# A hybrid decoder layer on eight cores: reordered rounds, and the sample's state scaled on ScalarE

**Profile.** The page is one execution under the profiler, slowest core; times in us unless marked ns, Lnnn a source line. Parts: engine busy times, 40 slices in busy tenths (PEclk is TensorE's granted clock), DMA queues, the critical chain, the costliest instruction groups (busy, mean ns, idle before and its releaser), DMA issues.

```text
span 935.8 us, 15198 instructions; the slowest of 8 cores (917.6 to 935.8 us)
## 1 busy us (share of the span) xinstructions
PE 821.4 (88%) x4804; PEld 414.1 (44%) x4804; DVE 420.2 (45%) x632; ACT 296.3 (32%) x614; POOL 364.5 (39%) x454
## 2 busy tenths in 40 slices
PE   0498648895989989779998999999999999999995
PEld 0443424453454455434444444444455555554442
DVE  1175356886688987776551422133322222221111
ACT  2252534454357557233323311123121111110111
POOL 3112524676567876635332541134411111002232
PEclk9898879999899999789999999999999999999998
DMA  8999594569455236789979498746554444401332
GB/s 176 167 167 202 82 223 70 110 127 189 100 129 182 75 107 147 141 244 238 240 186 163 81 163 151 136 131 207 157 91 68 68 69 68 68 1 46 114 111 90
DMA packets 80798, 123.68 MB, mean 132 GB/s; under 512 B 44353, under 2 KB 44481, under 8 KB 80082
## 3 DMA queue, kind: packets, MB, share of 16 engines
q0 software_dynamic: 20528, 49.82, 34.0%
q1 hardware_dynamic: 60194, 72.90, 27.8%
HBM read 139.86 MB, written 22.81 MB: 174 GB/s over the span
## 4 chain that ended last, share of the span: by engine, by line
PE 60%; DMA 19%; DVE 9%; issue 5%; POOL 3%; ACT 2%; SPq 1%; DVEq 0%; POOLq 0%; ACTq 0%
PE pp L459 39%; PE pp L624 17%; DMA xa<-xp 5%; DMA wI<-w_in 4%; DMA oabT<-oab 3%; PE pp L490 2%; DMA ktok<-kf 2%; DVE Pi L1101 2%; DMA x1d<-xr 2%; DVE xa L1031 1%; DMA Gbc<-s 1%; DVE Sst L1147 1%; DMA o_vp<-Pi 1%; ACT junk L719 1%; DMA o_ss<-Gbc 1%
## 5 line engine op out<-in xcount | busy, mean ns | idle before, releaser
L459 PE MATMUL pp<-hT,qk 128*128 128x512 bf16 x880 | 199.5, 382 | 2.6 <-DVE Gbc L1245 1.7
L459 PEld LDWEIGHTS pp<-hT,qk 128*128 128x128 bf16 x880 | 85.2, 98 | 101.1 <-issue 6.6
L719 ACT ACTIVATE junk<-pp 128x128 bf16<-128x128 f32 (+2 forms) x103 | 53.7, 522 | 220.5 <-PE pp L624 134.0
L459 PE MATMUL pp<-wI,hT 128*128 128x512 bf16 x512 | 118.0, 385 | 5.6 <-DVE qk L1118 2.3
L1209 DVE SCALAR_TENSOR_TENSOR mt<-pp,rm,Gbc 128x1024 f32<-128x1024 f32 x33 | 41.3, 1250 | 116.7 <-POOL rm L1412 116.7
L1515 POOL TENSOR_TENSOR xr<-mt,xr 128x1024 f32<-128x1024 f32 x33 | 80.4, 2438 | 33.4 <-DVE mt L1209 28.6
L1254 DVE TENSOR_TENSOR wI<-Pi,pp 128x512 bf16<-128x512 f32 x45 | 30.9, 687 | 125.0 <-ACT Pi L883 125.0
L459 PE MATMUL pp<-wO,oabT 128*128 128x512 bf16 x272 | 70.2, 418 | 17.1 <-DMA oabT<-oab 13.1
L459 PEld LDWEIGHTS pp<-wI,hT 128*128 128x128 bf16 x512 | 50.3, 99 | 69.2 <-issue 13.2
L1254 DVE TENSOR_TENSOR wI<-Pb,pp 128x512 bf16<-128x512 f32 x43 | 29.5, 687 | 106.7 <-ACT Pb L883 106.7
L883 ACT ACTIVATE Pi<-pp 128x512 f32<-128x512 f32 (+1 forms) x55 | 29.7, 540 | 128.6 <-PE pp L459 128.6
(11 more groups left out here) (257 smaller groups left out, 1253.2 us busy)
## 6 DMA issues: line engine op xcount, KB each, us to landing
x1d<-xr SPq DMA_DIRECT2D x17, 512.0 KB, 4.9
xr<-x1d SPq DMA_DIRECT2D x17, 512.0 KB, 3.8
qk<-w_gate POOLq DMA_DIRECT2D x33, 256.0 KB, 6.0
xa<-xp SPq DMA_DIRECT2D x16, 512.0 KB, 19.8
xr<-xp SPq DMA_DIRECT2D x16, 512.0 KB, 5.5
xa<-x1d SPq DMA_DIRECT2D x16, 512.0 KB, 5.2
yp<-xr SPq DMA_DIRECT2D x16, 512.0 KB, 2.7
qk<-w_up POOLq DMA_DIRECT2D x22, 256.0 KB, 7.0
```

The costliest lines, as they stand in the source:

```text
L459: i_ = e.matmul(out, lhsT=lhs(kc), rhs=rhs(kc), start=(kc == 0), stop=(kc == 7))
L719: e.activation(out=junk[:, 0:n], in_=src, func=AF.Square, scale=scale, accum_out=acc).then_inc(*out_ev[0].at(out_ev[1]))
```

**Starting point.**

| what | us |
|---|---|
| median of 3 runs (933.3 to 1041.87) | 933.8 |
| the profiled execution's own time | 937.39 |
| its span on the slowest core | 935.8 |
| spans of the eight cores | 917.6 to 935.8 |
| granted TensorE clock, die 0 / die 1 | 0.963 / 0.961 |
| TensorE busy | 821.4 (88%) |
| VectorE busy | 420.2 (45%) |
| GpSimd busy | 364.5 (39%) |
| ScalarE busy | 296.3 (32%) |

**Task.**

```python
mod = (silu(c) @ w_ada + b_ada)[:, None, :]
sh1, sc1, g1, sh2, sc2, g2 = split(mod, 6)
h = rmsnorm(x, norm_pre_mix) * (1.0 + sc1) + sh1
zq, zf, zi, zg, zu, zv = split(h @ w_in, ...)         # D 1024, six parts of 512
f = lb + (1 - lb) * sigmoid(zf);  k = 1 - f;  v = zi  # 4 heads of 128 x 128
S_t = diag(f_t) S_{t-1} + k_t v_t^T;  o_t = S_t^T q_t # S starts at 0 (prompt), at state_hgrn (sample)
oa = rmsnorm(o, gnorm_w) * silu(zg)
vn = layernorm(gelu(zv), ln_g, ln_b)                  # its last rows are an output
ob = gelu(zu) * (tril(w_s) @ vn + b_s)                # in chunks of 128 tokens
x = x + g1 * rmsnorm(concat(oa, ob) @ w_out, norm_post_mix)
h2 = rmsnorm(x, norm_pre_ffn) * (1.0 + sc2) + sh2
x = x + g2 * rmsnorm((silu(h2 @ w_gate) * (h2 @ w_up)) @ w_down, norm_post_ffn)
# outputs: x of prompt and sample, the final S of both, the last normalised value rows of both
```

**Modification.** The loads, transposes and stores of SyncE are issued in another order in each round; B0's scaling, shifting and transposes move from round 20 to round 21, behind the masked keys; the row gate_spread(0) is made earlier in round 9; the store of the prompt's value rows moves from round 20 to the end of round 19; tile 0's output projection and what hangs on it move one or two units down in REST; GpSimd's norm_rstd of B0 stands behind value_rstd; and the scaling of the sample's state by PLS goes from one VectorE instruction a sequence to four ScalarE activations (one for each head). The diff:

```diff
@@ -47,7 +47,7 @@
 REST = [u for u in UNITS[16:] if u[0] == 0]
 SEQ_AT = {R: list(range(4 * (R - 21), 4 * (R - 20))) for R in range(21, 25)}
 AFTER_UNIT = {0: [("biasS",), ("sc", 0), ("spt", 0)], 1: [("o", 0)], 3: [("gs", 1)], 4: [("gs", 2)],
-              6: [("wo", 0)], 10: [("gs", 3)], 11: [("tS", "S2", 0), ("tS", "S2", 1)]}
+              7: [("wo", 0)], 10: [("gs", 3)], 13: [("tS", "S2", 0), ("tS", "S2", 1)]}
 WD_AT = {n: [3 + n] for n in range(19)}
 UP_FIRST = {20: 8, 23: 16, 24: 20}
 UP_LAST = {19: 5, 22: 14, 23: 18, 24: 22}
@@ -129,10 +129,12 @@
         out += seqs[0:1]
         if v is not None:
             out.append(("zv", v))
+        if R == 9:
+            out.append(("gs", 0))
         if m is not None:
             out += [("ds", m), ("o", m)]
         if R == 9:
-            out += [("gs", 0), ("q",) + gh]
+            out.append(("q",) + gh)
         out += trc
         if x is not None and R < 10:
             out.append(("wo", x))
@@ -358,7 +360,7 @@
         e_o = Ev("pe_o", TO); e_osq = Ev("act_osq", [(i, h) for i in TO for h in range(4)]); e_po = Ev("pool_ro", TO); e_on = Ev("dve_on", TO)
         l_oT = Ev("ld_oabT", TO, 16)
         e_s0b = Ev("act_s0bf", range(NSAMP)); e_oi = Ev("pe_oi", range(NSAMP)); e_km = Ev("dve_ktm", range(NSAMP))
-        e_sds = Ev("pe_sds", range(NSAMP)); e_sn1 = Ev("dve_sn1", range(NSAMP)); e_sn2 = Ev("dve_sn2", range(NSAMP)); e_oic = Ev("act_oi", [0])
+        e_sds = Ev("pe_sds", range(NSAMP)); e_sn1 = Ev("act_sn1", range(NSAMP)); e_sn2 = Ev("dve_sn2", range(NSAMP)); e_oic = Ev("act_oi", [0])
 
         e_wo = Ev("pe_out", TO); e_dn = Ev("pe_down", YO[:-1] + ["half", YO[-1]])
         xseq_n = [("m", i) for i in TO] + [("d", i) for i in YO]
@@ -852,6 +854,13 @@
                 else:
                     e.wait_ge(*e_zu.by(0))
                 e.activation(out=s0bf[j % 2], in_=s0slot[j % 4], func=AF.Copy).then_inc(*e_s0b.at(j))
+                if j == 0:
+                    e.wait_ge(*e_PK.by((0, 0)))
+                e.wait_ge(*e_s0b.by(j))
+                for h in range(4):
+                    part = s0slot[j % 4][:, h * 128:(h + 1) * 128]
+                    i_ = e.activation(out=part, in_=part, func=AF.Copy, scale=PLS[:, h * 16 + j:h * 16 + j + 1])
+                i_.then_inc(*e_sn1.at(j))
 
             def gate_wide(n):
                 e.wait_ge(*md_done(2 if n == 1 else 5))
@@ -927,6 +936,8 @@
                 if v is not None:
                     spatial_values(v)
                     key_factor(*gh)
+                if R == 9:
+                    gate_spread(0)
                 if m is not None:
                     output_squares(m)
                 if s in NORM_OF_SLOT:
@@ -934,8 +945,6 @@
                         modulate(NORM_OF_SLOT[s], c)
                 if m is not None:
                     state_copy(m)
-                if R == 9:
-                    gate_spread(0)
                 if x is not None and R < EARLY:
                     out_square("m", x)
                 if R == 21:
@@ -979,15 +988,16 @@
                     gate_spread(1)
                 elif n == 4:
                     gate_spread(2)
-                elif n == 6:
+                elif n == 7:
                     out_square("m", 0)
                 elif n == 8:
                     norm_squares(("C", 0))
                 elif n == 9:
                     gate_wide(3)
-                    norm_squares("S2")
                 elif n == 10:
                     gate_spread(3)
+                elif n == 11:
+                    norm_squares("S2")
             for n, i in enumerate(DOWN[0]):
                 out_square("d", i)
                 if n - 1 in PAIR_AT:
@@ -1236,10 +1246,6 @@
                 if j + 1 < NSAMP:
                     mask_keys(j + 1)
                 slot = s0slot[j % 4]
-                e.wait_ge(*l_s0[j % 4].by(j // 4))
-                e.wait_ge(*e_s0b.by(j))
-                e.tensor_tensor(out=slot.rearrange("p (h v) -> p h v", h=4), in0=slot.rearrange("p (h v) -> p h v", h=4),
-                                in1=bc(PLS[:, j:j + 1], [[16, 4], [0, 128]]), op=ALU.mult).then_inc(*e_sn1.at(j))
                 e.wait_ge(*e_sn1.by(j))
                 e.wait_ge(*e_sds.by(j))
                 e.tensor_tensor(out=slot, in0=slot, in1=bank(b_of("seq", j)), op=ALU.add).then_inc(*e_sn2.at(j))
@@ -1303,8 +1309,10 @@
                     e.tensor_scalar(out=wO[:, 0:4 * D], in0=wO[:, 0:4 * D], scalar1=gnh[:, 0:1], scalar2=None, op0=ALU.mult).then_inc(*e_suD.at("gw"))
                 if R == 21:
                     mask_keys(0)
+                    value_rows(0)
+                    scale(("B", 0))
+                    shift(("B", 0))
                     product(units[0])
-                    value_rows(0)
                 for j in seqs[0:1]:
                     sequence(j)
                 if m is not None:
@@ -1341,9 +1349,6 @@
                     if r == 1 and s in NORM_OF_SLOT:
                         scale(NORM_OF_SLOT[s], range(2))
                     normed_values(v)
-                    if R == 20:
-                        scale(("B", 0))
-                        shift(("B", 0))
                     if R == 18:
                         sample_gain("S1")
                     for q in QUARTERS_AT.get(R, ()):
@@ -1359,14 +1364,14 @@
                     mixed(0)
                 if n == 2:
                     gated_outputs(0)
-                if n == 7:
+                if n == 8:
                     post_norm("m", 0)
                 if n == 9:
                     scale(("C", 0))
                     shift(("C", 0))
-                if n == 10:
+                if n == 12:
                     scale("S2")
-                if n == 11:
+                if n == 13:
                     sample_gain("S2")
             for n, i in enumerate(DOWN[0]):
                 post_norm("d", i)
@@ -1604,11 +1609,12 @@
                     keys(R - 6)
                 if R == 20:
                     keys(0)
-                    norm_rstd(("B", 0))
-                    blocks_upto(UP_FIRST[R])
                 if v is not None:
                     value_rstd(v)
                     value_gain(v)
+                if R == 20:
+                    norm_rstd(("B", 0))
+                    blocks_upto(UP_FIRST[R])
                 if x is not None:
                     residual("m", x)
                 if R == 21:
@@ -1635,14 +1641,14 @@
                     gated_mix(0)
                 if n == 1:
                     output_rstd(0)
-                if n == 6:
+                if n == 7:
                     out_rstd("m", 0)
                     residual("m", 0)
                 if n == 8:
                     norm_rstd(("C", 0))
-                if n == 9:
+                if n == 11:
                     norm_rstd("S2")
-                if n == 11:
+                if n == 13:
                     sample_shift("S2")
                 for j in WD_AT.get(n, ()):
                     if j == 14:
@@ -1745,9 +1751,6 @@
             load_group("2")
             for R in ROUNDS:
                 s, r, v, gh, m, x = of_round(R)
-                if R == 20:
-                    e.wait_ge(*e_vr.by(16))
-                    e.dma_start(out=o_vp, in_=vrows[16][:]).then_inc(*s_v.at(16))
                 if R == 21:
                     e.wait_ge(*e_vr.by(0))
                     e.dma_start(out=o_vs, in_=vrows[0][:]).then_inc(*s_v.at(0))
@@ -1762,20 +1765,25 @@
                 if R == 20:
                     load_s0(0)
                     load_s0(1)
+                if R < 20:
+                    if m is not None:
+                        mixed_transposed(m)
+                    keys_transposed(R - 6)
                 if x is not None and x > 1:
                     e.wait_ge(*x1_stored(x - 1))
                     load_x("x", x + 1 if x < 16 else 0)
                 for j in SEQ_AT.get(R, [])[0:1]:
                     store_s0(j)
-                if m is not None:
+                if m is not None and R >= 20:
                     mixed_transposed(m)
-                if R < 23:
+                if 20 <= R < 23:
                     keys_transposed(R - 6)
                 if r == 3 and R > 8 and s + 1 in NORM_OF_SLOT:
                     e.wait_ge(*e_trc.by((NORM_OF_SLOT[s], 7)))
                     load_group(NORM_OF_SLOT[s + 1])
                 if R == 20:
                     keys_transposed(0)
+                if R == 21:
                     pair_transposed(("B", 0))
                     load_pair(("B", 1))
                 for j in SEQ_AT.get(R, [])[1:2]:
@@ -1783,6 +1791,9 @@
                 if R == 19:
                     e.wait_ge(*e_trc.by(("A", 7)))
                     load_pair(("B", 0))
+                if R == 19:
+                    e.wait_ge(*e_vr.by(16))
+                    e.dma_start(out=o_vp, in_=vrows[16][:]).then_inc(*s_v.at(16))
                 if x is not None:
                     store_x1(x)
                 for j in SEQ_AT.get(R, [])[2:4]:
```

**After the run.** The kernel needs nearly the same time, 0.48% less.

| | before | changed |
|---|---|---|
| median, first measurement (20 runs each) | 933.08 us | 929.88 us |
| ratio | | 0.9952 [0.9931, 0.9974] |
| median, second measurement (16 and 7 runs) | 935.56 us | 929.68 us |
| ratio | | 0.9942 [0.9914, 0.9970] |
| the profiled execution's time / span | 937.39 / 935.8 us | 936.03 / 934.4 us |

The medians are of all runs; the ratios leave out runs in which one die ran long at a lower clock, and the comparison of spans by clock further down leaves out executions over 960 us.

A forecast was written before the change was run, and what follows sets the result against it. TensorE, busy 88% of the span, was taken to bound the kernel. Savings summed to 14 to 16 us, more than half given back: likeliest about 15 off, about 9 given back, 928 us, range 916 to 938.

The forecast's parts named there:

- about 15 us taken off: Whole kernel: waits removed before 515 us and at the last sample unit's row, summed to 14 to 16 us off.
- about 9 given back: Rounds 21 and on: sequence 2 and B1's transposes some 8 to 10 us late, giving back more than half.
- The gate row of round 9 sent first: Round 9: TensorE waited 4.06 us for the row ScalarE copies behind the squares; sent first, about 3 us return.
- The transposes of the mixed outputs issued ahead of the wait for x1's store: Before round 20: TensorE waited 9.55 us for a transpose behind a 14.91 us store; only about 5 us return.
- The store of the prompt's value rows one round earlier: Round 20: the store held VectorE's reciprocal for 4.14 us; one round earlier, about 2.5 us come back.
- The sample's output projection one unit later: Sample's output projection: issued one unit later, it saves its 2.75 us wait.
- The scaling of the sample's state on ScalarE: Sequences: VectorE loses sixteen 0.68 us multiplications, ScalarE gains some 1.1 us a sequence between silus; 1 to 3 us saved.
- The first pair of group B (B0) moved into round 21: Round 21: B1's loads follow B0, ScalarE stands at B1's squares, sequence 2 comes some 8 to 10 us late.
- 1 us gained at the masked keys: Round 21: the 4.00 us wait for masked keys goes, but a product still waits for B0's 8 us; 1 counted.
- 406, as forecast: SyncE's queue, round 21: B1's loads, issued at 394.92 before, come at about 406 and land near 413.
- The product that waits behind B0: Round 21: the product freeing the next unit's banks still waits for B0's 8 us of scaling and shifting.

The follow-up runs named there:

- early parts: Kernel before with only round 9's gate row made earlier and rounds 8 to 19's transposes issued ahead of the wait for x1's store: 934.35 us, ratio 0.9954.

**Why the prediction was right, and which of its steps missed.**

The forecast was 928 us against 933.8, as about 15 us taken off and about 9 given back. The time is 929.88 us (933.08 before, ratio 0.9952), and the main part of it is right: the early waits give back, and moving B0 takes most of it again. That the number came out so near is in part luck: two of the savings counted in did not stay, and a gain of 2.4 us that no term stood for came in. Term by term, by the median of eight cores (a stretch runs from one mark in TensorE's work to the next):

- The gate row of round 9 sent first, about 3 us: the stretch with it, from the state step of tile 1 to the first output projection, went from 21.5 to 18.8 us. Right.
- The transposes of the mixed outputs issued ahead of the wait for x1's store, about 5 us: the rounds from there to round 20 went from 199.7 to 194.1 us. Right; in a second execution the gain was 9.1 us. With these two parts alone the kernel took 0.9954 of the time before, and its trace gave 8.4 us.
- The store of the prompt's value rows one round earlier, about 2.5 us: this step failed. The saving came where it was looked for: VectorE's wait at the reciprocal (2.7 to 5.7 us on the eight cores before) went on four cores and is 0.5 to 2.0 us on the others, and TensorE's wait for VectorE behind it fell from 3.6 to 0.8 us. But it did not stay. TensorE has come to wait in the same round for the transposed mixed outputs, 2.5 to 8.4 us on every core of the changed kernel, at most 0.9 us before, and the stretch from round 20 to sequence 0 grew from 29.4 to 32.4 us. The prediction had put that loss at nothing. The lines below show why it came.
- The sample's output projection one unit later, 2.75 us: failed. The wait was 1.8 to 3.6 us on the eight cores before and is 1.1 to 3.0 us after. TensorE came one unit later, and the transpose came later too: 18.6 us from issue to landing in the core profiled, 15.4 before. Units behind it wait another 2.5 us in all for VectorE's product (0.4 before). The stretch from round 22 to the sample's bias matmul, ahead of it, did get 2.4 us shorter (75.6 to 73.2); no term stood for that, and its cause was not found.
- The scaling of the sample's state on ScalarE, 1 to 3 us (its four activations take 1.28 us a sequence, 1.1 was counted): with it put back on VectorE the kernel took 1.0014 [0.9959, 1.0069] of the time before, where the changed kernel took 0.9942 [0.9914, 0.9970], and the trace had 2.3 us more from sequence 0 to the bias matmul. Plausible in size, not settled.
- The first pair of group B (B0) moved into round 21, 8 to 10 us lost as the loads of the next pair (B1) come late, and 1 us gained at the masked keys: the loss was as named. ScalarE, in order, stood at B1's squares, TensorE waited 10.2 to 12.1 us for sequence 2's state on all eight cores, and the stretch from sequence 0 to round 22 grew from 20.6 to 28.5 us. B1's loads left 19.3 us behind the start of round 21's first unit (367.12 to 386.38 us); 406, as forecast, is 19.5 us behind its start at 386.5 before. The product that waits behind B0 was named too (TensorE waits 3.53 us for it here, 2.1 to 3.5 us on the eight cores, and 5.71 us in the kernel with B0 moved alone).

The main cause of the outcome: the order of SyncE's queue and the gate row give 8 to 12 us before round 20, and moving B0 behind the masked keys (8 us), with 2.5 to 3 us lost in round 20, gives most of it back. Moved alone it made the kernel 1.0104 [1.0060, 1.0149] of the time before; put back in the changed kernel it left 0.9881 [0.9796, 0.9966], with the wait for the state down from 10.2 to 12.1 us to at most 2.8 us. Sending B1's loads ahead of the other transposes, with B0 still late, brought 5 of the 8 us back in the trace (28.5 to 23.7 us) and none in the time, 0.9956 [0.9924, 0.9987]. A kernel in which B1's squares stand further down in ScalarE's own order, behind sequence 2, was not run.

The failed step, round 20. TensorE's wait for VectorE, before (core 2) and after (core 6):

```profile
377.16 1.73 PE L588 MATMUL pp<-ident,Gs 128*128 128x128 f32 x7 [4.64 <-DVE mt L1209]
```

```profile
349.65 1.06 PE L590 MATMUL pp<-ident,Gs 128*128 128x128 f32 x8 [0.47 <-DVE mt L1219]
```

And the transfers while the round's transpose of the mixed outputs was under way, before the change (378 to 383 us, core 2) and after it (350.5 to 361.2 us, core 6), by queue (packets, MB, share of 16 engines) and by issue (us to landing):

```profile
q1 hardware_dynamic: 2134, 0.58, 58.4%
q0 software_dynamic: 61, 0.10, 15.5%
...
oabT<-oab SPq DMA_TRANSPOSE x1, 3.4
```

```profile
q0 software_dynamic: 425, 0.76, 57.2%
q1 hardware_dynamic: 2203, 1.15, 53.3%
...
oabT<-oab SPq DMA_TRANSPOSE x1, 10.5
...
hSb<-hSb SPq DMA_TRANSPOSE x1, 11.3
```

GpSimd issues five weight blocks in the round before. In the kernel before, the last left at 366.61 us and the transpose followed at 378.01, 11.4 us later, when nearly all had landed; VectorE's wait for the store had made that room. In the changed kernel the last left at 343.24 and the transpose followed at 350.57, 7.3 us later, into them. From the start of VectorE's reciprocal to the issue of the transpose it is 5.7 us before and 5.8 after, so what came late is not the issue but the landing. The first masked key on VectorE waits for the last of these transposes:

```profile
368.00 0.35 DVE L1243 TENSOR_SCALAR p2b<-hSb,Esel 128x512 bf16<-128x512 bf16 x1 [11.81 <-DMA hSb<-hSb]
```

By the Trainium skill (DMA: Bandwidth & Descriptors, Queues, rings and completion order) a DMA engine takes turns between the queues that have work for it, packet by packet. The trace agrees as far as it goes: the transpose takes three times as long to land where GpSimd's queue takes 57.2% of the engines' time and not 15.5%.

Other runs narrow the cause down. With only the gate row and the early transposes moved, the kernel reaches round 20 as soon as the changed one (193.8 against 194.1 us for the rounds up to it), with the store still in round 20. TensorE on its core 1, with no idle time ahead:

```profile
372.14 3.61 PE L461 MATMUL pp<-wO,oabT 128*128 128x512 bf16 x16
```

There is no wait ahead of this projection on seven of its cores, and 3.5 us on the eighth; the transpose leaves 10.1 to 13.5 us behind the last weight block and lands in 3.2 to 4.0 us on seven cores, in 7.1 us on the one with the long wait. In all five traces with the store a round earlier, also with B0 back in round 20 or the scaling back on VectorE, it leaves 7.3 to 10.1 us behind the last block and lands in 5.9 to 10.6 us, and TensorE waits 2.3 to 8.5 us on every core. So neither the faster rounds, nor B0, nor the scaling brings this wait. What is left is the store and the order of GpSimd's work in round 20, which changed with it. The store alone put back, and a kernel without the weight loads at that place, were not run, so that it is the store and that the weight blocks slow the transpose is read from the traces.

**What to carry to other kernels.**

When an operation is moved to a later round, follow what it releases: here the pair's buffers let the next loads start, and an engine that works in order stood at them with the urgent work behind. A wait that is removed can bring a transfer forward into others that it used to follow, so look up in the trace what else is under way at the new time: here the same transpose landed in 3.4 us at its old place and in 10.5 us at its new one. And where the time is that of the slowest core, compare cores of like clock before judging a gain of half a per cent: here the same early parts gave 6.6 us on the cores of one clock and 2.1 us on those of the other.

**What the runs showed of the hardware.**

- One core's granted clock stayed at 0.81 from 130 to 260 us, in a stretch with TensorE busy throughout, while another core of the same execution had 0.97 there. Executions of the same kernel differed in which cores it was. Cores with a mean clock of 0.92 to 0.95 gained 2.1 us by the early parts of the change, cores at 0.955 and over 6.6. In the four traces that have such cores, 14 in all, they come in neighbouring pairs (0 and 1, 2 and 3, 6 and 7), and in one pair of a die without the other in each of them (cores 6 and 7 at 0.81 from 150 to 260 us with 4 and 5 at 0.97; cores 2 and 3 at 0.81 with 0 and 1 at 1.00). What chooses the pairs was not found.
- Four activations of 128x128 in place take 1.28 us together on ScalarE, one multiplication of 128x512 on VectorE 0.68 us.
- A DMA transpose of the mixed outputs landed 3.4 us after its issue with few weights on the way (GpSimd's queue at 15.5% of the DMA engines' time), 10.5 us beside weight blocks (57.2%), and 18.6 us beside down, gate and up weights (70.7%).
